# Releasing split-weight buffers by halves, and one low part made ahead of the additions to x

**Trace summary.** How to read it: one execution, slowest core, us unless ns; L and a number is a source line. 1 busy time by engine, 2 the same in 40 slices (tenths; PEclk the granted TensorE clock), 3 DMA queues, 4 the chain that set the end, 5 groups by cost and what they waited for, 6 DMA issues and landing times.

```text
span 2204.2 us, 33173 instructions
## 1 busy us (share of the span) xinstructions
PE 2141.0 (97%) x12373; PEld 1838.1 (83%) x12373; DVE 1561.5 (71%) x2768; ACT 1296.2 (59%) x2162; POOL 91.7 (4%) x52
## 2 busy tenths in 40 slices
PE   8999999999999989999999998999999999999998
PEld 7888988888888966888788897878887888978887
DVE  6777877767677476767776766577666776868676
ACT  6665766556555266655665566446555655566554
POOL 0001000000002220000000001100001000000001
PEclk9999999999999999999999989999999999999999
DMA  6454345544553432455455331135544554435552
GB/s 266 181 197 152 135 163 201 200 178 174 194 196 139 171 123 77 175 198 202 151 201 180 151 134 39 58 128 207 200 153 177 201 189 156 154 121 190 197 191 86
DMA packets 64954, 362.97 MB, mean 165 GB/s; under 512 B 7512, under 2 KB 8280, under 8 KB 32792
## 3 DMA queue, kind: packets, MB, share of 16 engines
q1 hardware_dynamic: 64368, 360.31, 45.1%
q0 software_dynamic: 128, 0.26, 0.1%
q10 hardware_dynamic: 296, 0.27, 0.0%
HBM read 359.77 MB, written 1.05 MB: 164 GB/s over the span
## 4 chain that ended last, share of the span: by engine, by line
PE 82%; DVE 10%; ACT 5%; issue 1%; DMA 0%; POOL 0%; DVEq 0%; ACTq 0%; SPq 0%; POOLq 0%
PE ps L202 80%; DVE WL L120 4%; ACT work L192 2%; PE ps L207 2%; DVE work L120 2%; ACT WH L192 2%; ACT XBt L192 1%; DVE XBt L131 1%; DVE work L131 1%; DVE small L120 1%; DVE small L131 1%; DVE work L157 0%; DVE work L125 0%; ACT L192 0%; DMA ring<-wts 0%
## 5 line engine op out<-in xcount | busy, mean ns | idle before, releaser
L202 PE MATMUL ps<-XBt,WH 128*128 128x512 f32 (+1 forms) x4208 | 1215.2, 355 | 18.2 <-DVE WL L120 6.8
L120 DVE TENSOR_TENSOR WL<-ring,WH 128x1024 fp32r<-128x1024 f32 x636 | 786.6, 1237 | 370.9 <-ACT WH L192 326.8
L192 ACT ACTIVATE WH<-ring 128x1024 fp32r<-128x1024 f32 (+1 forms) x662 | 701.3, 1059 | 358.8 <-PE ps L202 295.7
L202 PE MATMUL ps<-XBt,WL 128*128 128x256 f32 x3384 | 897.0, 280 | 0.0
L202 PEld LDWEIGHTS ps<-XBt,WH 128*128 128x128 f32 x4208 | 730.9, 190 | 127.0 <-DVE XBt L131 13.6
L202 PEld LDWEIGHTS ps<-XBt,WL 128*128 128x128 f32 x3384 | 642.8, 190 | 26.2
L202 PE MATMUL ps<-WH,HHt 128*128 128x512 f32 x712 | 280.0, 393 | 1.0 <-DVE WL L120 0.7
L202 PE MATMUL ps<-WL,HHt 128*128 128x512 f32 x712 | 277.7, 390 | 0.0
L202 PE MATMUL ps<-WH,HLt 128*128 128x512 f32 x712 | 275.2, 390 | 0.0
L192 ACT ACTIVATE work<-ps 128x256 f32<-128x256 f32 (+5 forms) x454 | 184.5, 414 | 71.5 <-PE ps L202 39.8
L192 ACT ACTIVATE work<-work 128x256 f32<-128x256 f32 (+6 forms) x222 | 98.8, 445 | 177.9 <-DVE work L120 174.2
(11 more groups left out here) (134 smaller groups left out, 1204.4 us busy)
## 6 DMA issues: line engine op xcount, KB each, us to landing
ring<-wts SPq DMA_DIRECT2D x248, 1024.0 KB, 5.8
ring<-wts SPq DMA_DIRECT2D x179, 512.0 KB, 3.8
ring<-wts SPq DMA_DIRECT2D x1, 1152.0 KB, 4.9
ct<-cons SPq DMA_DIRECT2D x1, 1086.5 KB, 5.8
Xt<-x SPq DMA_DIRECT2D x4, 256.0 KB, 5.4
out<-Xt SPq DMA_DIRECT2D x4, 256.0 KB, 2.0
work<-wts SPq DMA_DIRECT2D x1, 512.0 KB, 5.6
ring<-wts SPq DMA_DIRECT2D x1, 288.0 KB, 6.3
```

The lines of the kernel that those rows point to most:

```text
L120: self.done(self.e and self.e.tensor_tensor(out, a, b, op), inc)
L192: self.done(self.e and self.e.activation(out, a, f, **kw), inc)
L202: inst = self.e and self.e.matmul(out, l, r, start=start, stop=stop)
```

**Timings so far.**

| what | value |
|---|---|
| time, median of 3 (lowest to highest) | 2202.64 us (2202.43 to 2203.32) |
| the profiled execution's own time | 2206.02 us |
| its span in the profile | 2204.2 us |
| PE busy | 2141.0 us (97%) |
| DVE busy | 1561.5 us (71%) |
| ACT busy | 1296.2 us (59%) |
| POOL busy | 91.7 us (4%) |
| chain that ended last: PE, DVE, ACT | 82%, 10%, 5% |
| ACT WH waiting for PE, in all | 295.7 us, 159 times |
| DVE WL waiting for ACT WH, in all | 326.8 us, 216 times |
| PE matmuls waiting for DVE WL, in all | 14.9 us, 12 times |

**Computes.**

```python
def swiglu_ffn(x, w_gu, w_down):
    gate, up = jnp.split(x @ w_gu, 2, axis=-1)
    return (jax.nn.silu(gate) * up) @ w_down

x = x + 0.5 * swiglu_ffn(rmsnorm(x, ffn1_norm[i]), ffn1_w_gu[i], ffn1_w_down[i])
xn = rmsnorm(x, mix_norm[i])
x = x + nsa_mixer(xn, ...)            # or ab_mixer, even_mixer, odd_mixer
x = x + 0.5 * swiglu_ffn(rmsnorm(x, ffn2_norm[i]), ffn2_w_gu[i], ffn2_w_down[i])
```

**Change tried.** Pieces of 2048 columns get a second release: an increment `piece:a` behind the last matmul that reads their first 1024 columns. `gone` returns it for part 0, so `hi` of the first half of piece k+2 waits for this and no longer for the whole piece. The same new increment is set in each of the routines that use such pieces (`cm_pe`, `tms_pe`, `out_pe`, `out_quarter`, `back_pe` of two mixers, `values_pe`, `way_pe`). In `last_dve`, which ends the mixers nsa and od, the low part 0 of the next FFN's first piece stands ahead of the four additions, and only part 1 stays between them.

```diff
         def gone(name, part):
 
+            if part == 0 and f"{name}:a" in book.at:
+                return f"{name}:a"
             return f"{name}:{'gud'[part]}" if COLS[name] == 3072 and name[0] in "fg" else name
...
# cm_pe
-                              kt == 0 and not (head and u), kt == 7 and (u == 1 or not head), inc=piece if u == 1 and kt == 7 else None)
+                              kt == 0 and not (head and u), kt == 7 and (u == 1 or not head), inc=(piece if u else f"{piece}:a") if kt == 7 else None)
...
# tms_pe
-                            key = (piece if i else f"{piece}:i0") if j == nk - 1 else None
+                            key = (piece if i else f"{piece}:i0") if j == nk - 1 else f"{piece}:a" if i and nk == 4 and j == 1 else None
...
# out_pe, and likewise out_quarter, back_pe, values_pe, way_pe
-                      inc=(piece if i else f"{piece}:i0") if j == 3 else None)
+                      inc=(piece if i else f"{piece}:i0") if j == 3 else f"{piece}:a" if i and j == 1 else None)
...
         def last_dve(V, t):
 
+            lo(V, ahead(f"{t}_w0.1"), (0,))
             for n in range(2):
                 for i in range(2):
                     xv = X[:, i, n * 512:n * 512 + 512]
                     V.wait_ge(f"{t}_w{n}.1" + ("" if i else ":i0"))
                     V.tt(xv, ps[f"{t}.w{n}{i}"], xv, ADD, inc=f"{t}.x{i}{n}")
                 if n == 0:
-                    lo(V, ahead(f"{t}_w0.1"), (0, 1))
+                    lo(V, ahead(f"{t}_w0.1"), (1,))
                     if t in follow:
                         follow[t].dve(V, 0)
```

More of the change, by code:

```diff
@@ L1564, in values_pe @@
                     P.mm3(ps[use], XH[:, c * 4 + j, hs(i)], XL[:, c * 4 + j, hs(i)], wh[:, j * 512:j * 512 + 512],
-                          wl[:, j * 512:j * 512 + 512], c + j == 0, c + j == 4, inc=(piece if i else f"{piece}:i0") if j == 3 else None)
+                          wl[:, j * 512:j * 512 + 512], c + j == 0, c + j == 4, inc=(piece if i else f"{piece}:i0") if j == 3 else f"{piece}:a" if i and j == 1 else None)
                 if c:
```

**Forecast.** TensorE is busy for 97% of the span, so gains come only where it idles behind a split of weights, at seams between stages. Terms: 1.3 + 0.8 + 0.8 + 0.3 = 3.2 us; predicted 2199.5 us, range 2197.3 to 2201.8.

**Effect.** About level: a run takes 0.19% less time than it did.

The changed kernel takes 2199.9 us (median of 20 executions, 2196.86 to 2206.17), the kernel before, run beside it, 2204.16 us (20 executions, 2202.43 to 2208.07). The ratio is 0.9981, 95% interval 0.9975 to 0.9987: faster by 4.2 us, with 2.9 to 5.5 us inside the interval.

The account below looks back on a forecast made before the run.

Parts of the forecast that it names:

- nsa and od: Ends of both mixers: low part of x starts at about 874.35, not 875.00; 0.65 us less each, 1.3 us for both.
- ab and ev: Ends of both mixers: VectorE loses its 0.45 us wait for the high part; about 0.4 us each, 0.8 us in all.
- The gates: In pl0 and pl1 ScalarE waits 0.61 us for the whole piece before the next high parts; 0.4 us each taken.
- Inside the mixers: Most waits for split weights there lie beside a busy TensorE; given 0.3 us.
- The way to a slower kernel that was named: Both seams: moved low part awaits an unlanded weight load, delays additions about 1 us each; near 2204.5 us; slower by over 0.2%: 0.03.
- The clock as a rival: TensorE's clock makes the gain: no shift of matmul starts at the seams without half-clock stretches; no chance given.

**Why the prediction came out right, and which terms were mis-sized.**

The prediction gave 2199.5 us, 3.1 us under the 2202.64 us that it had, and 0.75 for a change within 0.2%. The kernel took 2199.9 us against 2204.16 us beside it, ratio 0.9981 (0.9975 to 0.9987): 4.2 us, 0.19%, faster beyond the noise; the interval (0.13 to 0.25%) reaches over the line of 0.2%. That the time itself was met within 0.4 us is in part luck: the kernel before measured 1.5 us more beside it than the 2202.64 us that the prediction started from, and the gain was 1.1 us more than forecast. Within the sum, a gain at two seams that was too small and gains in the gates that did not come offset each other.

**Main cause: at the seams between a mixer and the next FFN, splitting the FFN's first weights no longer stands between the additions to x and the low part of x.** TensorE's wait for that low part at the end of nsa fell from 1.2 us to 0.2 us. Between the same two matmuls, where the clock stood at its upper level in both traces, the changed kernel took 0.90 us less at the end of nsa, 0.90 at od, 0.38 at ab and 0.35 at ev: 2.5 of the 4.2 us, at four seams. With the half releases kept only at the seams and in the gates, and the low part still moved ahead of the additions, the kernel took 2201.37 us against 2203.58 us, ratio 0.9984 (0.9974 to 0.9994); with half releases only inside the mixers and no move, 2203.52 us, ratio 0.9995 (0.9987 to 1.0004), no difference that can be told. (The recorded ratios are not the quotients of the medians.)

**The two parts of the change need each other.** With the half releases alone, and the low part back behind the additions, nsa and od gained 0.33 and 0.31 us (whole kernel 2201.71 us, ratio 0.9985). With the low part ahead of the additions but buffers freed whole they lost 2.53 and 2.37 us (2209.92 us, ratio 1.0024): VectorE then stands idle for 5.06 us ahead of that low part, whose high part waits for a buffer that TensorE frees only with its last matmul on the piece, and the additions are held up behind it. At nsa 2.0 us of the loss are this wait, and 0.5 us came behind it, while the clock stood at its lower level (0.69 on average of 5 us). The same operation in the same place costs nothing once the half is freed early: it ended 0.88 us before the first addition could start.

**nsa and od, predicted 0.65 us each, measured 0.90.** The low part of x was to start as soon as two of its high pieces were made, and it did. The mechanism was right and the size too small: the step let the high part of x start where it was, at 873.48 us. It had come straight behind two high parts of weights, ending at 873.38 us. With one of them done early, ScalarE was waiting 0.96 us for the transposes and started with them: 0.28 us earlier relative to TensorE (878.34 less the 5.14 us by which TensorE was later at that point is 873.20). The low part of x started at 879.22, on the same scale 874.08 and not the 874.35 of the prediction.

**ab and ev, predicted 0.4 us each, measured 0.38 and 0.35.** The step said that VectorE would lose its wait of 0.45 us for the high part. At ab that wait is gone: in the kernel after the two low parts start at 315.21 us, straight behind the addition.

**The gates, predicted 0.4 us each.** This step failed. It took ScalarE's wait of 0.61 us for a whole piece as time on the way to the end, with a value of 0.4 us that was not worked out from rows. At pl1 the change in time between the same two matmuls is 0.01 us. The half release did let ScalarE and GpSimd start earlier (the high parts at 2180.79 and not 2181.15 us), but what held TensorE up was VectorE's chain of small operations, one of which stands still while GpSimd makes its low part. First the timeline of pl1 of the kernel before, VectorE and GpSimd:

```profile
2183.43 2.35 DVE L120 TENSOR_TENSOR small<-small 128x2 f32<-128x2 f32 x1
...
2187.07 1.23 DVE L120 TENSOR_TENSOR WL<-ring,WH 128x1024 fp32r<-128x1024 f32 x1
...
2183.37 2.39 POOL L120 TENSOR_TENSOR WL<-ring,WH 128x1024 fp32r<-128x1024 f32 x1 [8.40 <-ACT WH L192]
```

and of the kernel after:

```profile
2183.20 2.49 DVE L131 SCALAR_TENSOR_TENSOR small<-small 128x2 f32<-128x2 f32 x2
...
2187.18 2.56 DVE L120 TENSOR_TENSOR WL<-ring,WH 128x1024 fp32r<-128x1024 f32 x2
...
2183.07 2.41 POOL L120 TENSOR_TENSOR WL<-ring,WH 128x1024 fp32r<-128x1024 f32 x1 [7.94 <-ACT WH L192]
```

GpSimd starts earlier (2183.07, on a trace that is 0.16 us later), and the stall of about 2.2 us only falls on an earlier pair of small operations (0.36 us otherwise; the one it fell on before takes 0.16 us otherwise). The chain has the same operations and the same stall in it, so it ends where it did (2187.18 against 2187.07). The Trainium skill, "SBUF — State Buffer", section "SBUF: two separate sides", says that VectorE, with two inputs in SBUF, and a GpSimd instruction that reads SBUF take a shared pair of ports by an exclusive lock for a whole instruction. The trace agrees: an operation on two elements per partition took 2.35 us and ended with GpSimd's (2185.78 and 2185.76).

At pl0 0.83 us went, but that is not the change's own: the kernels without any release in the gates show 0.96 and 0.92 us there as well. What differs is one weight load on the chain of waits. Before:

```profile
1670.36 2.42 POOL WL L120
1672.84 5.68 DMA ring<-wts
```

and in the kernel with the low part moved and buffers freed whole, which has the same program there:

```profile
1672.22 2.42 POOL WL L120
1674.70 4.72 DMA ring<-wts
```

The load took 5.68 us in one execution and 4.72 in the other. Against the two kernels without releases in the gates, those that have them show no clear gain: two kernels stand at 1.20 and 1.17 us, 0.25 us better, and the whole change at 0.83, 0.1 us worse. In all three GpSimd starts its low part about 1.1 us sooner, but takes 2.7 and not 2.4 us, and the load behind it took 5.25, 5.30 and 5.41 us; in the whole change 0.2 us were given back at 1697 us.

**Inside the mixers, predicted 0.3 us, measured 0.43 us**, at the start of nsa. It is there in the three kernels that have releases inside the mixers, and in no other. At 720.47 us TensorE stood idle for 0.21 us before a low part; in the kernel after that wait is gone. The 0.3 us was, like the gates' 0.4, not worked out from rows. Parts of nsa and ev where the clock stood at its lower level in one of the two traces are not measured by this.

**The way to a slower kernel that was named did not happen.** It was that the low part ahead of the additions waits for a weight load that has not landed. At nsa that low part ended 0.88 us before the first addition could start. The danger was the other thing that a high part waits for, its buffer, as the kernel with the low part moved and buffers freed whole showed.

**What stays open.** The changes between matmuls add up to 3.0 us without pl0; the times say 4.2 us, with 2.9 in the interval. Three more places moved: +0.29 us between two FFNs (500 to 530), -0.34 us inside nsa (784 to 800) and -0.26 us between two FFNs (1055 to 1100), -0.3 us in all. At each, in one of the two traces, an engine of the chain stood still for 0.3 to 0.4 us although it waited for nothing that the profile shows: first VectorE in the kernel after (0.04 us in the kernel before), then VectorE (0.06 after) and ScalarE, both in the kernel before.

```profile
500.84 0.40 issue
```

```profile
798.46 0.41 issue
...
1081.61 0.32 issue
```

It goes by kernel: the first two places changed alike in the three kernels with half releases inside the mixers, the third alike in the four with any half release. Why an engine stands still there is open. So is the rest of the gap of about 1 us; the stretches with the clock at its lower level in one of the traces, some 58 us, cannot be compared.

**The clock as a rival.** It does not make the gain: the 2.5 us at the seams are taken where it stood at its upper level in both traces, and at a mean granted clock of 0.991 the kernel with half releases at the seams and in the gates, and the move, has a median of 2200.94 us (5 executions) against 2203.22 us (11) of the kernel before on the same chip. But much of the spread goes with it: the kernel before went from 2202.28 us at 0.992 (median of 5) to 2211.37 us at 0.987 (2). An estimate that takes this out, a straight line through all 103 executions of the six kernels with one slope for all (1.4 us for each 0.001 of mean clock; the whole change ran in another series than the rest), puts the whole change 4.6 us under the kernel before, the seams with the move 3.9, the half releases alone 3.1 and those inside the mixers 0.6 us under it, and the move alone 2.0 us over it, each give or take 0.8 us.

**What to carry to other kernels.**

When an engine works through its list in order, an operation may go ahead of urgent ones only if everything it waits for is ready that early. So look at its release first: a buffer freed by halves turned a loss of 2.5 us per seam into a gain of 0.9. And where a stall keeps its length, as VectorE's 2.2 us beside GpSimd in the last gate, starting it earlier gained nothing, as it still fell inside the same chain. For a change of 0.2%, compare the same instructions in both traces over stretches at the same clock; the spans of two executions said 2204.2 and 2204.4 us.

**What the runs showed of the hardware.**

The granted clock fell to 0.50 while TensorE was 100% busy: 5.00 of 5.00 us in each window from 735 to 775 us in the trace after, with the clock at 1.00 until 755 and no idle time of TensorE that the profile shows. The same matmuls ran at 1.00 from 755 to 765 us in the trace before. In the kernel with the low part moved and buffers freed whole a drop followed TensorE's idle time at both seams; the Trainium skill, "TensorE: Matmul & The Clock Gate", Part 1, says that activity releases the throttle and idle time brings it back, which agrees with the 0.69 and 0.66 there but not with the drop at 755 us. A drop need not cost anything either: near the end of ab the clock stood at its lower level in the trace before, around 300 us, and not in the trace after. From 290 to 304 us the kernel before took 1.49 us more, and by 309 us it had made up 1.61 us, as the kernel after waited there for low parts of weights (1.3 us in two waits).
